# Softmax attention by pairs of heads: scores on two row groups, V as the weights, each head's products behind its own transposes

## The chip, the cores and the metric

One core of a Trainium2 chip runs the whole program. The metric is the device time of one execution in microseconds. Five engines run side by side, each taking its own instructions in the order in which they are written, and wait for each other through semaphores: TensorE (PE; its weight loads are shown as PEld), VectorE (DVE), ScalarE (ACT), GpSimd (POOL), and SyncE (SP), which issues the DMAs.

## The reference

Two transformer-like layers follow each other on 1024 tokens of width 1024, all in float32. Four heads of 64 dimensions each are used by every attention branch. What matters here are the softmax branches:

```python
# branch B: banded attention, window 128, with a sink      (SWA)
# branch A: compressed + selected + banded (window 512)    (CMP, SEL, WIN)
s = einsum(q, k) * Dh**-0.5 - slope[h] * distance        # masked
p = masked_softmax(s)                                     # per query row
o = einsum(p, v)
y_a = g0 * o_cmp + g1 * o_sel + g2 * o_win
# second layer: forgetting attention, causal               (FGT)
logits = einsum(q, k) * scale + c[query] - c[key]
o = einsum(softmax(logits), v)
```

Branch C is a stick-breaking attention and branch D a retention. Each branch's output is multiplied by `silu(z)` and goes through a merge product and an output product; the second layer has a convolution, a pooling, an output product, a feed-forward of width 4096 and a gate.

## The kernel before

Activations lie feature by feature: 128 features on the partitions, 1024 tokens along the free dimension. A dense product of a 128-wide block of output features runs in eight or ten **parts**; a part is one 128x128 weight chunk against 1024 tokens, as three float32r products (high x high, high x low, low x high), each on two halves of 512 tokens. So a part is six matmuls (line 659).

One list, `TIMELINE`, gives the order of all work, and each engine walks it and issues what is its own. `spread(dense, steps)` (line 110) lays the steps of an attention branch between the dense parts of another product, in proportion to `weight(ev)`. The SWA steps lie between the 80 parts of the merge product of branch D; the compressed attention (`cmp`), then SEL and WIN, between the 80 parts of the merge product of C; FGT between projection parts of the second layer, together with the convolution's taps on VectorE (`conv`).

A softmax **unit** `u` is one head and one block of 128 queries against `nb` blocks of 128 keys: 32 units each of SWA (1 or 2 blocks), SEL (1 to 8), WIN (1 to 5) and FGT (1 to 8), 468 blocks in all. Step `u` of `soft` does, in this order on TensorE: the products of unit `u-3` (line 858: P transposed as the weights, V's 64 columns moving, two passes per block in plain float32, into `ps7`), the transposes of unit `u-2` (line 836, into `ps6`, at most four at a time), and the scores of unit `u` (line 887: three float32r products on the 64 rows of its head, all keys of the unit in the two banks of `ps4`; a mask by a bf16 product with the identity where one is needed). VectorE adds the bias while it copies the scores to one of three ring buffers (line 1891, FGT 1887), takes the row maximum (line 1897), works out 1/denominator times the gate in two or three small steps (lines 1870 to 1877), and scales the product of unit `u-3` as it leaves `ps7` (lines 1852, 1857) into `ytok`, which is token by token. ScalarE takes the exponential with its row sum (line 1313) and copies the transposes out of `ps6` (line 1304). When a branch is done, 16 transposes (line 730) turn `ytok` to feature-major.

Of the kernel before, what the change touches and what calls it, by code (L numbers as in the profile page):

```python
# [6 lines left out]
ALU = mybir.AluOpType  # L7
# [88 lines left out]

def weight(ev):

    if ev[0] == "soft":
        u, first, n = ev[1:]  # L100
        return 1.5 + sum(0.5 * unit(v)[4] for v in (u, u - 2) if first <= v < first + n)
    if ev[0] == "stick" and ev[1] < NSTICK:
        return 1.0 + (HALF - stick_q0(ev[1])) / P
    return 5.0 if ev[0] == "pause" else 2.0
# [19 lines left out]
def unit(u):  # L124

    ph, r = ("SWA", "SEL", "WIN", "FGT")[u // 32], u % 32
    if ph == "FGT":
        h, i = r // NB, r % NB
    else:
        h, i = 2 * (r // 16) + r % 2, r % 16 // 2  # L130
    lo = {"SWA": max(0, i - 1), "SEL": 0, "WIN": max(0, i - 4), "FGT": 0}[ph]
    return ph, h, i, lo, i + 1 - lo

KTILE = [{"SWA": unit(u)[1] // 2, "SEL": 0, "WIN": 1, "FGT": unit(u)[1] // 2}[unit(u)[0]] for u in range(128)]
KSPLITS = [u for u in range(128) if u == 0 or (unit(u)[0], KTILE[u]) != (unit(u - 1)[0], KTILE[u - 1])]

QKEY = [(unit(u)[0], unit(u)[1] // 2, unit(u)[2]) for u in range(128)]
QFIRST = [u for u in range(128) if u == 0 or QKEY[u] != QKEY[u - 1]]  # L140
QLAST = [u - 1 for u in QFIRST[1:]] + [127]
QID = [int(np.searchsorted(QFIRST, u, side="right")) - 1 for u in range(128)]


def batches(u):
    return -(-unit(u)[4] // 4)

FAC_STEPS = [2 if unit(u)[0] == "FGT" else 3 for u in range(128)]  # L150
FAC_END = [int(v) for v in np.cumsum(FAC_STEPS)]
BATCH_END = [int(v) for v in np.cumsum([batches(u) for u in range(128)])]


NRET, NSTICK, NSWA, NSEL, NWIN, NFGT = NB, H * 12, 32, 32, 32, 32
U_SWA, U_SEL, U_WIN, U_FGT = 0, 32, 64, 96
# [14 lines left out]
def soft_events(first, n):  # L171
    out = []
    for u in range(first, first + n + 3):
        if u < first + n and u in KSPLITS:
            out.append(("ksplit", u))
        out.append(("soft", u, first, n))
    return out
# [51 lines left out]
def list_timeline():  # L229
# [3 lines left out]
    def z_events(br):  # L233
        ev = dense_part_events([br + "z0", br + "z1"])
        return ev + [("ytrans", br, 0), ("ytrans", br, 1)]
# [50 lines left out]
def number_tiles():  # L286

    g, tiles = 0, {}
    for ev in TIMELINE:
# [10 lines left out]
        elif ev[0] == "mix":  # L300
            tiles["yE0"] = g
            g += 2
# [2059 lines left out]
```

## Time and profile before

| | us |
|---|---|
| median of 3 runs | 2864.52 (2863.51 to 2866.34) |
| the profiled execution | 2866.92 |
| its span, first to last instruction | 2864.9 |
| TensorE busy in it | 2675.0 |
| VectorE, ScalarE, GpSimd busy | 923.5, 818.3, 873.8 |

The three busy times of the last line lie beside TensorE's; what counts is which of them TensorE waits for, and where. The granted TensorE clock (PEclk) is given as a share of 2.4 GHz; its lower level is 0.5.

### The profile page before, as it was taken

The page shows a single profiled execution, that of the slowest core. Times are in us where ns is not written, and L with a number is a line of the kernel's source. Part 1 is how long each engine was busy: PE and PEld are TensorE (multiplying, and loading weights), DVE is VectorE, ACT ScalarE, POOL GpSimd, SP SyncE. Part 2 cuts the span into 40 slices and gives each one's busy share as a digit, 9 for nine tenths or more (in the row PEclk, how much of TensorE's full clock was granted, in tenths as well). Part 3 has the DMA queues.
Part 4 walks back from the last instruction along what each step waited for, and adds up shares of the span by engine and source line. Part 5 has one row for each costly group of instructions (what it writes and reads, how often), then busy time and mean ns, then how long its engine had stood idle before and what let it go on. Part 6 is the DMA issues. An engine that isn't in the chain of part 4 may idle for free.

```text
span 2864.9 us, 30315 instructions
## 1 busy us (share of the span) xinstructions
PE 2675.0 (93%) x12580; PEld 2132.9 (74%) x12580; DVE 923.5 (32%) x1435; ACT 818.3 (29%) x1219; POOL 873.8 (31%) x492
## 2 busy tenths in 40 slices
PE   7799999999998999999998999698999999999896
PEld 5677778666686777787876777487888888888785
DVE  5213440233302544411147465504122222222423
ACT  4102441344322444422222333223211111111321
POOL 2112212444322111144632121234333232333633
PEclk8889999999998999999989999899999999999898
DMA  7001101100011000011212000120111111111111
GB/s 290 30 23 43 33 29 45 37 19 19 15 51 54 10 19 17 8 47 43 103 73 67 16 23 17 33 97 29 51 45 52 45 45 51 52 51 45 50 37 68
DMA packets 34440, 134.84 MB, mean 47 GB/s; under 512 B 3648, under 2 KB 4096, under 8 KB 32896
## 3 DMA queue, kind: packets, MB, share of 16 engines
q1 hardware_dynamic: 33984, 131.85, 13.3%
q8 instruction: 101, 1.65, 0.2%
q10 hardware_dynamic: 320, 1.05, 0.1%
q14 instruction: 35, 0.29, 0.0%
HBM read 123.45 MB, written 8.39 MB: 46 GB/s over the span
## 4 chain that ended last, share of the span: by engine, by line
PE 88%; DVE 5%; ACT 3%; POOL 2%; issue 2%; DMA 0%; POOLq 0%; SPq 0%; ACTq 0%; DVEq 0%
PE slot L659 55%; PE slot L705 12%; PE ps L887 4%; PE ps L858 3%; PE ps L836 2%; PE ps L737 2%; PE ps L920 1%; PE ps L911 1%; PE ps L924 1%; PE ps L937 1%; DVE cacc L2097 1%; PE ps L780 1%; POOL wlo L1500 1%; PE ps L763 1%; ACT zs L1226 0%
## 5 line engine op out<-in xcount | busy, mean ns | idle before, releaser
L659 PE MATMUL slot<-xhi,whi 128*128 128x512 f32 x2192 | 716.0, 408 | 57.6 <-ACT zs L1226 16.9
L659 PE MATMUL slot<-xlo,whi 128*128 128x512 f32 x2192 | 693.4, 398 | 0.0
L659 PE MATMUL slot<-xhi,wlo 128*128 128x512 f32 x2192 | 689.6, 396 | 0.0
L1500 POOL TENSOR_TENSOR wlo<-raw,whi 128x1024 fp32r<-128x1024 f32 (+1 forms) x169 | 429.0, 2539 | 835.1 <-ACT whi L1134 835.1
L659 PEld LDWEIGHTS slot<-xhi,whi 128*128 128x128 f32 x2192 | 406.5, 194 | 146.6 <-issue 65.3
L659 PEld LDWEIGHTS slot<-xlo,whi 128*128 128x128 f32 x2192 | 421.7, 192 | 92.2
L659 PEld LDWEIGHTS slot<-xhi,wlo 128*128 128x128 f32 x2192 | 421.3, 192 | 92.5
L1134 ACT ACTIVATE whi<-raw 128x1024 fp32r<-128x1024 f32 (+1 forms) x169 | 186.1, 1101 | 317.7 <-PE slot L705 174.1
L705 PE MATMUL slot<-uhi,whi 128*128 128x512 f32 x512 | 158.3, 390 | 0.0
L705 PE MATMUL slot<-ulo,whi 128*128 128x512 f32 x512 | 157.8, 389 | 0.0
L705 PE MATMUL slot<-uhi,wlo 128*128 128x512 f32 x512 | 157.6, 389 | 0.0
L1572 POOL TENSOR_TENSOR ulo<-tbuf,uhi 128x1024 fp32r<-128x1024 f32 x32 | 77.7, 2430 | 220.9 <-ACT uhi L1275 220.9
L858 PEld LDWEIGHTS ps<-brv,pbuf 128*128 128x128 f32 x936 | 128.2, 198 | 19.9 <-ACT cb L1372 5.8
L1799 DVE TENSOR_TENSOR mm<-slot,mm 128x1024 f32<-128x1024 f32 x56 | 68.6, 1224 | 229.3 <-PE slot L705 228.4
L1787 DVE SCALAR_TENSOR_TENSOR tbuf<-slot,tab 128x1024 f32<-128x1024 f32 x32 | 39.2, 1224 | 302.4 <-PE slot L659 302.3
L1304 ACT ACTIVATE pbuf<-ps 128x512 f32<-128x512 f32 (+3 forms) x176 | 79.5, 452 | 176.1 <-PE ps L836 174.6
L858 PE MATMUL ps<-brv,pbuf 128*128 128x64 f32 x936 | 123.7, 275 | 5.6 <-ACT cb L1372 3.3
L1558 POOL TENSOR_TENSOR mm<-mm,zs 128x1024 f32<-128x1024 f32 x24 | 58.1, 2421 | 210.3 <-DVE zs L1711 210.3
L1275 ACT ACTIVATE uhi<-tbuf 128x1024 fp32r<-128x1024 f32 x32 | 33.9, 1061 | 297.0 <-DVE tbuf L1790 297.0
L705 PEld LDWEIGHTS slot<-uhi,whi 128*128 128x128 f32 x512 | 95.5, 188 | 22.4 <-issue 3.0
L705 PEld LDWEIGHTS slot<-uhi,wlo 128*128 128x128 f32 x512 | 96.1, 188 | 20.2
L705 PEld LDWEIGHTS slot<-ulo,whi 128*128 128x128 f32 x512 | 96.1, 188 | 20.1
(315 smaller groups left out, 3079.1 us busy)
## 6 DMA issues: line engine op xcount, KB each, us to landing
raw<-wstream SPq DMA_DIRECT2D x129, 512.0 KB, 3.3
raw<-wstream SPq DMA_DIRECT2D x40, 640.0 KB, 3.9
ada<-wada SPq DMA_DIRECT2D x7, 1024.0 KB, 19.9
mm<-xT SPq DMA_DIRECT2D x2, 2048.0 KB, 9.8
ada<-wada SPq DMA_DIRECT2D x2, 2048.0 KB, 27.2
mm<-xT SPq DMA_DIRECT2D x8, 512.0 KB, 4.5
res_dram<-mm SPq DMA_DIRECT2D x8, 512.0 KB, 3.0
res<-res_dram SPq DMA_DIRECT2D x8, 512.0 KB, 6.7
```

The costliest lines, as they stand in the source:

```text
L659: o = mm_(outs[:, half * HALF:(half + 1) * HALF], w[b % 2][:, k_w, :], x[:, k_x, half * HALF:(half + 1) * HALF], start=first and j == 0, s ...
L705: o = mm_(slot[(g + t) % 2][:, half * HALF:(half + 1) * HALF], w[:, kc, t, :], x[:, kc, half * HALF:(half + 1) * HALF], start=kc == 0 and ...
L737: o = mm_(ps7[:, place * NB + tb:place * NB + tb + 1], src[:, tb * P:(tb + 1) * P], t_("ones", 0, 1), start=first and tb == 0, stop=last a ...
L836: o = nc.tensor.transpose(ps6[:, (c - 4 * bi) * P:(c - 4 * bi + 1) * P], sring[m % 3][:, c * P:(c + 1) * P], t_("ident"))
L858: o = mm_(ps7[:, 0:DH], ptr[:, c * P:(c + 1) * P], v, start=c == 0, stop=c == nb - 1)
L887: o = mm_(ps4[:, c0:c1], q_[r0:r0 + DH, :], k_[r0:r0 + DH, lo * P + c0:lo * P + c1], start=j == 0, stop=j == 2)
L1134: nc.scalar.activation(flat(whi[b % 2])[:, 0:n], (raw1 if b == 1 else raw)[:, 0:n], ACT.Copy).then_inc(w_hi, 1)
L1304: nc.scalar.activation(ptr[:, bi * HALF:bi * HALF + w], ps6[:, 0:w], ACT.Copy).then_inc(s_ptsb, 1)
L1500: tt(flat(wlo[b % 2])[:, 0:n], (raw1 if b == 1 else raw)[:, 0:n], flat(whi[b % 2])[:, 0:n].bitcast(F32), ALU.subtract).then_inc(w_lo, 1)
L1558: tt(mm[:, n, :], mm[:, n, :], zs[0][:], ALU.add).then_inc(sum_done, 1)
L1572: tt(ulo[:, n, :], tbuf[n % 2][:], uhi[:, n, :].bitcast(F32), ALU.subtract).then_inc(u_lo, 1)
L1799: v.tensor_tensor(mm[:, n, :], slot[gg % 2][:], mm[:, n, :], ALU.add).then_inc(slot_free[gg % 2], 1)
```

## The change

Two heads now go together. A **pair** `p` is one 128-query block of heads `2t` and `2t+1`: 64 pairs, 16 of each branch, with its query blocks outside SWA in the order 0, 7, 1, 6, 2, 5, 3, 4. A **piece** `c` of a pair is up to four key blocks.

```diff
+SOFT_WEIGHT = {"scores": 0.18, "turn_p": 0.12, "values": 0.18}
+QORDER = (0, 7, 1, 6, 2, 5, 3, 4)
 def soft_events(first, n):
+    def scores(p):
+        rows = [("row", p, a) for a in range(2)] if pair(p)[0] == "FGT" and pair(p)[2] == 0 else []
+        return rows + [ev for c in range(pieces(p)) for ev in (("scores", p, c), ("bias", p, c))]
+    def products(p):
+        return [ev for c in range(pieces(p)) for a in range(2)
+                for ev in (("turn_p", p, a, c), ("values", p, a, c))]
+    out += [("ksplit", first), ("qsplit", first), ("qsplit", first + 1)] + scores(first) + [("exp", first)]
+    for p in range(first, first + n):
+        this, ahead = products(p), []
+        if p + 1 < first + n:
+            ahead = scores(p + 1)
...
+        out.append(("factor", p))
+        out.append(this.pop(0))
+        while ahead:
+            step = 1 if ahead[0][0] == "row" else 2
+            out += ahead[:step]
+            ahead = ahead[step:]
+            if ahead and len(this) > 1:
+                out.append(this.pop(0))
+        out += this[:-1]
+        if p + 1 < first + n:
+            out.append(("exp", p + 1))
+        out.append(this[-1])
     def z_events(br):
+        return ev + [("ymul" if br in "BA" else "ytrans", br, n) for n in range(2)]
@@ TensorE @@
+            def scores(p, c):
+                pe.wait_ge(s_biased, 2 * (PIECE0[p] + c))
...
+                for j, (q_, k_) in enumerate(((q_h, k_h), (q_h, k_l), (q_l, k_h))):
+                    for a in range(2):
+                        r = slice(a * DH, a * DH + DH)
+                        o = mm_(psb[a][:, 0:w], q_[r, :], k_[r, c0:c0 + w], start=j == 0, stop=j == 2)
+            def turn_p(p, a, c):
+                pe.wait_ge(s_scaled, 2 * p + a + 1)
+                pe.wait_ge(s_ptsb, turn_index(p, a, c))
+                for j in range(n):
+                    o = nc.tensor.transpose(ps6[:, j * P:(j + 1) * P], ring[p % 2][:, a, (b0 + j) * P:(b0 + j + 1) * P],
+                                            t_("ident"))
+            def values(p, a, c):
+                pe.wait_ge(s_ptsb, turn_index(p, a, c) + 1)
...
+                for j in range(n):
+                    o = mm_(ps7[a * DH:a * DH + DH, 0:P], value_tile(p, a, b0 + j), ptr[:, a, j * P:(j + 1) * P],
+                            start=b0 + j == 0, stop=b0 + j == pair(p)[4] - 1)
@@ TensorE, retention @@
-                    if n >= 2:
-                        pe.wait_ge(r_st, n - 1)
+                    if n >= 1:
+                        pe.wait_ge(r_st, n)
@@ ScalarE @@
+            def exponentials(p):
+                act.wait_ge(s_negmax, p + 1)
+                for a in range(2):
...
+                    nc.scalar.activation(r, r, ACT.Exp, bias=nmx[:, at_:at_ + 1],
+                                         accum_out=den[:, at_:at_ + 1]).then_inc(s_exp, 1)
+            def turned_p(p, a, c):
+                act.wait_ge(s_pt, turn_index(p, a, c) + 1)
+                nc.scalar.activation(ptr[:, a, 0:w], ps6[:, 0:w], ACT.Copy).then_inc(s_ptsb, 1)
@@ VectorE @@
+            def bias(p, c):
+                dve.wait_ge(s_scores, PIECE0[p] + c + 1)
...
+                if c == pieces(p) - 1:
+                    dve.wait_ge(s_biased, 2 * PIECE0[p + 1])
+                    ins = v.tensor_reduce(nm, ring[p % 2][:, :, 0:nb * P], AX, ALU.max, negate=True)
+            def factor(p):
+                dve.wait_ge(s_exp, 2 * p + 2)
+                link(v.tensor_scalar(d, d, TINY, None, ALU.max))
+                link(v.reciprocal(f, d))
+                if ph in ("SEL", "WIN"):
+                    link(v.tensor_tensor(f, f, gates[:, i, g0:g0 + 4:3], ALU.mult))
+                for a in range(2):
+                    r = ring[p % 2][:, a, 0:nb * P]
+                    v.tensor_scalar(r, r, fac[:, at_ + a:at_ + a + 1], None, ALU.mult).then_inc(s_scaled, 1)
+            def outputs(p):
+                dve.wait_ge(s_out, 2 * PIECE0[p + 1])
+                    v.tensor_tensor(y, ps7[:, 0:P], y, ALU.add).then_inc(s_norm, 1)
```

The output `yfm` is feature-major from the start, so the 16 transposes after B, A and the second layer's attention fall away (`ymul` multiplies by `silu(z)` directly), and with them two copies on VectorE before the last projection. In the retention each head of a couple writes its own bank and TensorE no longer waits for itself between them. The compressed attention's last product also takes V as its weights. The two rows of FGT that hold the key's forgetting sum are made for both heads before the first scores of a pair, into two buffers.

**TensorE before**, at the end of SEL: `L858` the products of a unit of seven blocks, `L836` the transposes of one of eight blocks (four and four), `L887` the scores of a third, of one block, `L659` the dense part.

```order
L858 MATMUL ps<-brv,pbuf_76 128x64 x7
L836 MATMUL ps<-tab,pbuf_75 128x128 x4
L887 MATMUL ps<-khi,qp 128x128
L887 MATMUL ps<-brkl,qp 128x128
L887 MATMUL ps<-khi,qp 128x128
L836 MATMUL ps<-tab,pbuf_75 128x128 x4
L659 MATMUL slot<-xhi,whi_57 128x512 x2
L659 MATMUL slot<-xlo,whi_57 128x512 x2
L659 MATMUL slot<-xhi,wlo_59 128x512 x2
L858 MATMUL ps<-brv,pbuf_76 128x64 x8
```

Products, transposes and scores follow each other between two dense parts, and each belongs to another unit; the dense part and the scores stand between a unit's transposes and its products.

**TensorE after**, in WIN, from the first products of pair 34 (two blocks) to the first transposes of pair 35 (five blocks): `L698` is the dense part, `L918` the products (now 64 weight columns), `L905` the transposes, `L890` the scores, both heads of each of the three products (x2).

```order
L918 MATMUL ps<-ptr,brv 64x128 x2
L890 MATMUL ps<-khi,qp 128x128 x2
L890 MATMUL ps<-brkl,qp 128x128 x2
L890 MATMUL ps<-khi,qp 128x128 x2
L905 MATMUL ps<-tab,ring_80 128x128 x2
L698 MATMUL slot<-xhi,whi_58 128x512 x2
L698 MATMUL slot<-xlo,whi_58 128x512 x2
L698 MATMUL slot<-xhi,wlo_60 128x512 x2
L918 MATMUL ps<-ptr,brv 64x128 x2
L905 MATMUL ps<-tab,ring_81 128x128 x4
```

Between the last scores of pair 35 and its first transposes (`ring_81`) stand two transposes, one dense part and one group of products, all of pair 34.

**TensorE after**, a little ahead in WIN, the products of pair 33 (five blocks, `ring_81`) and the first transposes of pair 34 (`ring_80`):

```order
L905 MATMUL ps<-tab,ring_81 128x128 x4
L698 MATMUL slot<-xhi,whi_58 128x512 x2
L698 MATMUL slot<-xlo,whi_58 128x512 x2
L698 MATMUL slot<-xhi,wlo_60 128x512 x2
L918 MATMUL ps<-ptr,brv 64x128 x4
L905 MATMUL ps<-tab,ring_81 128x128
L918 MATMUL ps<-ptr,brv 64x128
L905 MATMUL ps<-tab,ring_81 128x128
L918 MATMUL ps<-ptr,brv 64x128
L905 MATMUL ps<-tab,ring_80 128x128 x2
```

Three of the four groups of products now stand directly behind the transposes that they need.

**VectorE after**, for one WIN pair of five blocks and the start of the next: `L1891` the bias, `L1898` the maximum over both heads, `L1929` the output of the pair before, `L1912` to `L1916` the factor, `L1919` the new scaling of P.

```order
L1891 SCALAR_TENSOR_TENSOR ring_81<-tab,ps 128x512 x2
L1891 SCALAR_TENSOR_TENSOR ring_81<-tab,ps 128x128 x2
L1898 TENSOR_REDUCE nmx<-ring_81 128x2
L1929 TENSOR_TENSOR yfm<-ps,yfm 128x128
L1912 TENSOR_SCALAR den<-den 128x2
L1913 RECIPROCAL fac<-den 128x2
L1916 TENSOR_TENSOR fac<-fac,gates 128x2
L1919 TENSOR_SCALAR ring_81<-ring_81,fac 128x640 x2
```

The factor and the scaling of P stand ahead of the transposes now; before, the factor was needed only when the product left `ps7`.

## Rows read from the trace of the kernel before

**Rows 1.** The page, busy time of the engines

```profile
PE 2675.0 (93%) x12580; PEld 2132.9 (74%) x12580; DVE 923.5 (32%) x1435; ACT 818.3 (29%) x1219; POOL 873.8 (31%) x492
```

**Rows 2.** Windows: us, busy PE, PEld, DVE, ACT, POOL (x instructions), PEclk, DMA share, GB/s

```profile
927.60:1220.00 292.40, 274.88 (x1510) 219.63 (x1511) 142.43 (x392) 134.30 (x284) 47.80 (x45) 0.94 0.05 15
882.00:927.60 45.60, 33.68 (x335) 28.18 (x335) 15.89 (x22) 10.21 (x14) 12.56 (x5) 0.80 0.06 18
265.00:455.00 190.00, 177.07 (x877) 142.28 (x877) 71.76 (x235) 82.79 (x182) 37.87 (x28) 0.97 0.10 33
1577.00:1789.00 212.00, 202.11 (x1051) 161.37 (x1052) 117.24 (x206) 72.22 (x159) 35.91 (x38) 0.94 0.06 18
```

**Rows 3.** Timeline around one full-window head: start us, us, instruction

```profile
1021.04 0.49 PE L887 MATMUL ps<-khi,qp 64*128 64x512 f32 x1
...
1021.38 0.39 PE L887 MATMUL ps<-brkl,qp 64*128 64x512 f32 x1
...
1021.61 0.46 PE L887 MATMUL ps<-khi,qp 64*128 64x512 f32 x2
...
1022.02 0.27 PE L887 MATMUL ps<-khi,qp 64*128 64x128 f32 x1
...
1022.22 0.74 PE L659 MATMUL slot<-xhi,whi 128*128 128x512 f32 x2
...
1022.79 0.63 PE L659 MATMUL slot<-xlo,whi 128*128 128x512 f32 x2
...
1023.71 1.00 PE L858 MATMUL ps<-brv,pbuf 128*128 128x64 f32 x8
...
1024.55 0.61 PE L836 MATMUL ps<-tab,sbuf 128*128 128x128 f32 x4
...
1025.09 0.49 PE L887 MATMUL ps<-khi,qp 64*128 64x512 f32 x1
```

**Rows 4.** Timeline, TensorE, products on 64 weight columns

```profile
143.98 0.45 PE L805 MATMUL ps<-dv,dt 128*64 128x64 f32 x8
144.36 0.73 PE L659 MATMUL slot<-xhi,whi 128*128 128x512 f32 x2
```

**Rows 5.** Timeline, TensorE, matmuls on two and on four row groups

```profile
897.54 4.02 PE L969 MATMUL ps<-kct,brq 64*128 64x32 f32 x64
...
919.36 2.01 PE L986 MATMUL ps<-vc,pbuf 32*128 32x64 f32 x64
```

**Rows 6.** Timeline, TensorE, plain fp32 with 384 columns moving

```profile
623.75 0.81 PE L924 MATMUL ps<-skl,tab 128*128 128x384 f32 x2
624.39 0.55 PE L937 MATMUL ps<-brv,ska 128*128 128x64 f32 x4
```

**Rows 7.** Timeline, hand-offs from TensorE to VectorE to ScalarE

```profile
1023.18 0.82 DVE L1897 TENSOR_REDUCE nmx<-pbuf 128x1 f32<-128x640 f32 x1
...
1024.04 0.83 ACT L1313 ACTIVATE pbuf<-pbuf,nmx 128x640 f32<-128x640 f32 x1 [2.23 <-DVE nmx L1897]
...
1024.87 0.29 ACT L1379 ACTIVATE qp<-brq 128x128 fp32r<-128x128 f32 x1
...
1025.25 0.60 ACT L1304 ACTIVATE pbuf<-ps 128x512 f32<-128x512 f32 x1
```

**Rows 8.** VectorE groups by shape, 920 to 1230 us: busy us, mean ns | idle

```profile
L1897 DVE TENSOR_REDUCE nmx<-sbuf 128x1 f32<-128x640 f32 x13 | 10.7, 820 | 0.0
...
L1891 DVE SCALAR_TENSOR_TENSOR sbuf<-tab,ps 128x512 f32<-128x512 f32 x5 | 3.4, 687 | 5.2 <-PE ps L887 5.2
```

**Rows 9.** Line 2095, VectorE: ns min/median/max, starts

```profile
L2095 DVE TENSOR_SCALAR cacc<-cu,vec x2: 732/738/745, 1517.4 to 1590.2; 128x1024 f32<-128x1024 f32 x2
```

**Rows 10.** ScalarE groups by shape, 920 to 1230 us

```profile
L1313 ACT ACT_TABLE_LOAD x7 | 9.0, 1283 | 0.1
...
L1304 ACT ACTIVATE pbuf<-ps 128x128 f32<-128x128 f32 x28 | 7.7, 276 | 24.0 <-PE ps L836 24.0
```

**Rows 11.** The chain of waits before the pool products: start us, us

```profile
1851.97 1.15 DVE pbuf L2177
...
1853.30 1.14 DVE pbuf L2177
...
1857.09 3.75 PE ps L1119 x4
```

More of the change, by code:

```diff
@@ L94, in last_part @@
     return ev[2] == PARTS[BLOCKS[ev[1]][0]] - 1
+SOFT_WEIGHT = {"scores": 0.18, "turn_p": 0.12, "values": 0.18}
 def weight(ev):
-    if ev[0] == "soft":
-        u, first, n = ev[1:]
-        return 1.5 + sum(0.5 * unit(v)[4] for v in (u, u - 2) if first <= v < first + n)
+    if ev[0] in SOFT_WEIGHT:
+        return SOFT_WEIGHT[ev[0]] * piece(ev[1], ev[-1])[1]
+    if ev[0] in ("bias", "exp", "factor", "qsplit", "ksplit"):
+        return 0.0
+    if ev[0] == "cmp":
+        return 1.0
     if ev[0] == "stick" and ev[1] < NSTICK:
         return 1.0 + (HALF - stick_q0(ev[1])) / P
-    return 5.0 if ev[0] == "pause" else 2.0
+    return {"pause": 2.5, "row": 0.7, "fprep": 1.0}.get(ev[0], 2.0)
 NTAPS_EARLY = 28
@@ L120, in spread, with pair, pieces, piece @@
     return out + steps[done:]
[L124 to L130, printed above, removed]
-    lo = {"SWA": max(0, i - 1), "SEL": 0, "WIN": max(0, i - 4), "FGT": 0}[ph]
[L132 to L156, printed above, removed]
+QORDER = (0, 7, 1, 6, 2, 5, 3, 4)
+def pair(p):
+    ph, r = ("SWA", "SEL", "WIN", "FGT")[p // 16], p % 16
+    t, i = r // 8, r % 8 if ph == "SWA" else QORDER[r % 8]
+    lo = {"SWA": max(0, i - 1), "SEL": 0, "WIN": max(0, i - 4), "FGT": 0}[ph]
+    return ph, t, i, lo, i + 1 - lo
+NPAIR = 64
+KTILE = [{"SWA": pair(p)[1], "SEL": 0, "WIN": 1, "FGT": pair(p)[1]}[pair(p)[0]] for p in range(NPAIR)]
+KSPLITS = [p for p in range(NPAIR) if p == 0 or (pair(p)[0], KTILE[p]) != (pair(p - 1)[0], KTILE[p - 1])]
+def pieces(p):
+    return -(-pair(p)[4] // 4)
+PIECE0 = [int(v) for v in np.cumsum([0] + [pieces(p) for p in range(NPAIR)])]
+def piece(p, c):
+    return 4 * c, min(4, pair(p)[4] - 4 * c)
+NRET, NSTICK, NSWA, NSEL, NWIN, NFGT = NB, H * 12, 16, 16, 16, 16
+U_SWA, U_SEL, U_WIN, U_FGT = 0, 16, 32, 48
 STICK = [(h, half, j) for h in range(H) for half in range(2) for j in range(4 * half + 3, -1, -1)]
@@ L172, in soft_events @@
     out = []
[L173 to L176, printed above, removed]
+    def scores(p):
[9 more added lines that the diff above has]
+            ahead = scores(p + 1)
+            if p + 1 in KSPLITS:
+                out.append(("ksplit", p + 1))
+        if p + 2 < first + n:
+            out.append(("qsplit", p + 2))
+        out.append(("factor", p))
[10 more added lines that the diff above has]
+        out.append(this[-1])
     return out
@@ new lines, in forget_row @@
+            def forget_row(p, a):
+                t = pair(p)[1]
+                if (t, a) == (0, 0):
+                    pe.wait_ge(f_ci, 1)
+                    wait_evacuated(pe, "Ef")
+                pe.wait_ge(s_biased, 2 * PIECE0[p])
+                pe.wait_ge(f_cb, 2 * t + a)
+                h = 2 * t + a
+                for half in range(2):
+                    o = mm_(psb[half], t_("ident")[0:4, h:h + 1].to_broadcast([4, P]),
+                            ct[0:4, half * HALF:(half + 1) * HALF], start=True, stop=True)
+                o.then_inc(f_bc, 1)
@@ L1107, in _ @@
                 elif ev[0] == "mix":
[L1109 to L1111 removed]
+                    pe.wait_ge(s_norm, NPAIR)
                     pe.wait_ge(m_pw_in, 2)
```

427 lines of the change are left out of this document (182 added, 245 removed).

## The prediction

> **What bounds the kernel now.** I read the page's busy times first: TensorE is busy for 2675 of 2864.9 us and no other engine for a third of the span [rows 1]. So a change counts where it adds or removes TensorE's time or makes it wait. Then the windows of the stretches that the change touches [rows 2]: SEL and WIN last 292.4 us with TensorE busy for 274.9 (idle 17.5), FGT 212 with 202.1 (idle 9.9), SWA 190 with 177.1 (idle 12.9), and the compressed attention ahead of SEL 45.6 with 33.7. VectorE and ScalarE are busy for less than half of SEL and WIN, so throughput of theirs binds nothing. The last reading is the timeline of one head [rows 3], for what each piece costs on TensorE. Let the reader see that products, transposes, scores and dense part start one behind the other with no wait: the order written out gives every result of the other engines a whole step to arrive.
>
> **Prices on TensorE, from starts.** A 512-column matmul of the scores or of a dense part takes 0.23 us (1021.38 to 1021.61; four in the 0.92 from 1022.79 to 1023.71) [rows 3]. Eight passes of the products take 0.84 to the first transpose, 0.11 each, and four transposes 0.33 plus the way into the scores [rows 3]. That way is 0.20 instead of 0.11 after the last transpose, and the first score matmul takes 0.34 (1021.04 to 1021.38) for 0.23: 0.20 for going from 128 rows to 64. Going back, 1022.02 to 1022.22 and then 0.57 for two matmuls (to 1022.79) for 0.46: again 0.20. The Trainium skill, TensorEngine Tiling (Array Packing), section Key Properties, says that changing the tiling mode drains TensorE; the trace agrees, with these 0.20. It speaks against this change, which adds a third mode.
>
> **The scores.** They take 132 matmuls of 512 columns in SEL and WIN and, counted from the list, 36 of 384, 36 of 256 and 84 of 128; at 0.45 ns a column and not below 0.11 each that is 49.9 us, in FGT 26, in SWA 11. Do two heads on rows 0 to 63 and 64 to 127 run at once? No row shows it at 512 columns. The nearest do at 32 and 64: 64 matmuls alternating over two row groups take 4.02 us, 63 ns each, and over four groups 2.01, 31 ns each, where a single one is 0.11 [rows 5, 3]. Bounds: nothing gained to half; I take half by these rows: -25, -13, -5.5, together **-43**.
>
> **The products.** The weights are now 64 columns and 128 move. Eight narrow loads and matmuls alternating over the two column halves take about 0.23 from first to last start [rows 4], so a narrow load is some 0.05. But a plain float32 pass of 384 columns takes 0.32 (two from 623.75 to 624.39) [rows 6], so 128 columns take 0.11: the pass costs what it did, only what sets it has changed. Gain **0**. The Trainium skill, TensorEngine Tiling (Array Packing), Performance Considerations, advises this swap for 64 or fewer moving columns, together with two column tiles at once. By it the sum would be 51 us lower (rival 5); the row of plain float32 decides for the sum.
>
> **The changes of tile.** Narrow to wide: 144.21 (the last of eight, 0.22 before their end at 144.43) to 144.36 is 0.15 for 0.05, then the first load is bare, 0.1 [rows 4]; wide to narrow about 0.15, since the bare load is half. I take 0.17 on the mean; bounds 0 and 0.20. Counted from the two orders, with a run of scores, masks, transposes, products or parts as one: 159 to 255 in SEL and WIN, 63 to 134 in FGT, 63 to 93 in SWA, 197 more: **+16, +12, +5**.
>
> **The new chain.** Before, a unit's transposes came two steps after its scores. Now they come in the next pair, and the factor and a scaling of P lie ahead of them. From the end of the last scores of a five-block pair to its first transpose: hand-off 0.1 (transposes end at 1025.16, the copy starts at 1025.25) [rows 3, 7]; bias of the one-block second piece twice, 0.5; maximum over 1280 columns 1.5 (0.82 for 640, 0.69 for 512: 1.04 ns a column) [rows 8]; two exponentials 1.8 (the next starts 0.83 after the first) [rows 7]; three small steps 0.6; scaling of 640 columns 0.5 (0.738 for 1024) [rows 9]; hand-offs 0.2. That is 5.2; by the same rows 6.0, 6.8 and 7.7 for six, seven and eight blocks. TensorE has in this time, by the order shown for pair 35, two transposes 0.2, a part 1.4, four passes 0.45 and three changes of tile 0.55: 2.6. So it waits 2.6. Over the sixteen large pairs of SEL and WIN (one part in between for fifteen, none for pair 33) the waits are 4.9, 3.6, 2.4, 1.2 twice in SEL and 3.8, 2.6, 1.6, 1.2, 2.4, 2.5, 1.6, 1.2 in WIN: **41**. Behind the waiting transposes all dense parts are queued; ScalarE and VectorE then wait for those.
>
> The small pairs' exponentials stand on ScalarE behind the large pair's last copy: copy end to first transpose 1.9 to 2.7, against the last products and sometimes a part: 15 us over fifteen pairs. A group of products directly behind its transposes waits for their end, hand-offs and the copy, 0.28 for 128 columns [rows 10] and 0.60 for 512 [rows 7], where it would need 0.2 to start: 0.5 to 0.8 more. There are 53 in SEL and WIN (22 of one block, 20 of four), **33**; 16 in FGT, 10; 2 in SWA. Eight second pieces of scores wait 1 us for the bias of the first, in the same banks: 8. The first pair has nothing between scores and transposes: 4, with a table load of 1.28 [rows 10]. SEL and WIN: 101. FGT has two parts where SEL has one: 16.5 for the large pairs, 4 for convolution taps on VectorE inside the chain, 5.5 for small pairs and the start, 10 above: 36. SWA has four parts in its chain of some 5: 12, for the start and the table loads of ScalarE.
>
> **The sum.** The new weights put 61 parts beside SEL and WIN instead of 68: 9.6 us go to the compressed attention, whose idle 11.9 takes about half, so 5 come back. SEL and WIN: 274.9 - 9.6 - 25 + 16 + 101 = 357, +65, and 5: **+70**. FGT: -9.9 - 13 + 12 + 36, and 4 less for the rows: **+21**. SWA: 5 of its idle go, -5.5, +5, +12: **+6.5**. The retention saves about 0.85 of paired scores and waits per step, eight times, hidden by nothing: -6; the bound is 0, if the earlier wait for VectorE shows. 48 transposes go, -5; two copies of 1.15 ahead of the pool products, which bound there [rows 11], -2.3; the compressed product -1: together **-14.5**. This makes +83. Two terms no row prices alone: dense evacuations and table loads falling into the new chains, between 0 and 45, I take **12**; and the clock. It was 0.94 where TensorE was busy 94% and 0.80 where it was busy 74% [rows 2]; SEL and WIN come to about 72%. At 0.80 its 257 us of work take 45 more; at 0.94 nothing. Half, since waits absorb part: **22**. So +117 on the profiled 2866.9, 2984; the median of the runs stood 2.4 below it: **2981**.
>
> **Rivals.** (1) The waits are hidden and the change pays: without the 149 us of waits and without the last two terms, +83 becomes -66, 2798. It speaks for it that VectorE and ScalarE are half idle; against it, the wait is one of latency and the rows give each link. It decides where the waits come to less than 66 us, under half of mine: 0.10 for any gain. (2) Half of the waits, because chains begin earlier than I let them or scalings and small steps overlap: 2981 - 75 - 17 = 2889; 0.17 for 2875 to 2935. (3) The clock falls by the whole 45, FGT's too, and the dense evacuations hit the chains: 3025 to 3100, 0.17. (4) The row groups don't run at once at 512 columns: +43, 3024; 0.05. (5) The products take half after all, on two column halves at once: 936 passes of 0.11 are 103 us, half of it back, 2930; 0.03, since the order never puts the two halves side by side. That is the swap of the Trainium skill's TensorEngine Tiling (Array Packing), Performance Considerations. My forecast, 2935 to 3025, has 0.45; no change, 0.03.
>
> **How the numbers follow.** The range 2875 to 3065 leaves out rival 1 and the upper half of 3. A measurement of this kernel tells 0.2% (6 us) from no change. Faster 0.10, same 0.03, slower 0.87.
>
> **What would show it.** In SEL and WIN, TensorE idle for some 100 us, most of it before transposes (waiting for the scaling on VectorE) and before products (waiting for ScalarE's copy); the stretch from first scores to last products at 340 to 375 us; two heads' score matmuls starting within some 10 ns; product passes of 0.11 with gaps of 0.15 to 0.2 around each group; PEclk below 0.94 there; retention, SWA and the stretch before the last projection nearly unchanged. It would be wrong if TensorE reached the transposes after their data: then its idle time stays at 20 us, and the saved scores show as time.

## The result: 6.7% slower

The changed kernel takes 3054.98 us (median of 4 runs, 3052.19 to 3056.78), the kernel before 2864.02 (4 runs, 2862.69 to 2866.34). The ratio is 1.0665, with a 95% interval of 1.0647 to 1.0683: 191 us more, where 117 were forecast. The page of the changed kernel, to be read against [rows 1]:

```profile
PE 2694.7 (88%) x12532; PEld 2077.1 (68%) x12532; DVE 945.0 (31%) x1288; ACT 808.1 (26%) x1203; POOL 868.0 (28%) x476
```

TensorE's share falls from 93% to 88%; the other engines' busy times moved by less than 3%. Where the time went is read from windows that begin and end at the same dense part in both kernels: the retention, SWA, the merge product of C (compressed attention, SEL and WIN), and FGT. Columns as in [rows 2]. Before:

```profile
139.80:236.70 96.90, 95.97 (x442) 74.82 (x441) 19.90 (x35) 7.88 (x8) 14.43 (x11) 0.84 0.07 22
260.90:430.30 169.40, 156.81 (x784) 125.42 (x785) 70.31 (x234) 81.18 (x181) 35.64 (x26) 0.97 0.09 30
878.40:1218.70 340.30, 308.85 (x1845) 247.71 (x1845) 160.73 (x414) 147.35 (x300) 61.67 (x50) 0.92 0.05 16
1563.10:1788.30 225.20, 207.04 (x1074) 163.97 (x1072) 130.50 (x214) 78.02 (x167) 40.33 (x41) 0.93 0.06 19
```

After:

```profile
140.60:224.20 83.60, 82.80 (x442) 64.81 (x441) 19.86 (x35) 7.88 (x8) 14.49 (x11) 0.92 0.08 26
248.40:458.10 209.70, 167.25 (x784) 116.61 (x784) 64.51 (x170) 78.99 (x181) 36.50 (x26) 0.92 0.08 24
906.80:1357.10 450.30, 324.54 (x1845) 229.68 (x1845) 173.60 (x351) 143.66 (x300) 62.74 (x50) 0.87 0.04 12
1699.80:1975.90 276.10, 219.95 (x1073) 152.41 (x1071) 145.57 (x198) 73.61 (x151) 32.70 (x25) 0.88 0.05 16
```

The four stretches make -13, +40, +110 and +51, together +188; the spans of the two profiled executions, from which the windows come, lie 186 us apart (2864.9 and 3050.5). Span less TensorE's busy time is its idle time: it rises by 30 us in SWA, 94 in C's merge and 38 in FGT, 162 in all. Its busy time rises too, by 10, 16 and 13, though the forecast had the same work 15 us shorter; the granted clock in the next-to-last columns falls from 0.97, 0.92 and 0.93 to 0.92, 0.87 and 0.88.

The waits of TensorE in SEL and WIN (957.5 to 1357.1); columns are the us in total, the times, and the longest:

```profile
PE ps L905 <- DVE ring L1919: 79.3, 29, 7.4
PE ps L918 <- ACT ptr L1341: 31.6, 55, 0.8
PE ps L890 <- DVE ring L1891: 7.4, 8, 1.6
```

The same view of SWA's stretch:

```profile
PE ps L905 <- DVE ring L1919: 24.0, 15, 3.4
PE ps L890 <- POOL qp L1625: 8.4, 1, 8.4
PE slot L698 <- ACT zs L1254: 8.2, 5, 2.3
```

And of FGT's:

```profile
PE ps L905 <- DVE ring L1919: 39.3, 15, 5.9
PE ps L918 <- ACT ptr L1341: 9.0, 16, 0.7
PE ps L890 <- DVE ring L1886: 7.9, 1, 7.9
```

`L905` are transposes that wait for the scaling of P, `L918` products that wait for the copy of their own transposes, `L890` second score pieces that wait for the bias of the first (in SWA, the first scores that wait for the split of the queries, 5.8 us before the change). The one such wait in FGT, 7.9 us, is for a bias that stood on VectorE behind four steps of another computation (1848.17 to 1854.93). One chain of a WIN pair of five blocks, whose last scores end at 1211.06 (timeline, TensorE left out up to its last row):

```profile
1211.10 0.49 DVE L1891 SCALAR_TENSOR_TENSOR ring<-tab,ps 128x128 f32<-128x128 f32 x2 [0.65 <-PE ps L890]
...
1211.62 1.49 DVE L1898 TENSOR_REDUCE nmx<-ring 128x2 f32<-128x1280 f32 x1
...
1213.14 0.83 ACT L1333 ACTIVATE ring<-ring,nmx 128x640 f32<-128x640 f32 x1 [1.23 <-DVE nmx L1898]
...
1213.97 0.81 ACT L1333 ACTIVATE ring<-ring,nmx 128x640 f32<-128x640 f32 x1
...
1214.90 0.17 DVE L1912 TENSOR_SCALAR den<-den 128x2 f32<-128x2 f32 x1 [1.17 <-ACT ring L1333]
...
1215.65 1.01 DVE L1919 TENSOR_SCALAR ring<-ring,fac 128x640 f32<-128x640 f32 x2
...
1216.26 0.65 PE L905 MATMUL ps<-tab,ring 128*128 128x128 f32 x4 [2.85 <-DVE ring L1919]
```

From 1211.06 to 1216.26 are 5.20 us, and TensorE had work for 2.35 of them. Such an undisturbed chain is what the forecast summed. Others are disturbed, as at the end of SEL:

```profile
1094.20 1.28 ACT L1254 ACT_TABLE_LOAD   x1
1095.49 1.02 ACT L1254 ACTIVATE zs<-slot 128x1024 f32<-128x1024 f32 x1
...
1096.62 1.22 DVE L1742 TENSOR_TENSOR zs<-slot,zs 128x1024 f32<-128x1024 f32 x1 [13.58 <-ACT zs L1254]
...
1097.92 2.34 POOL L1590 TENSOR_TENSOR mm<-mm,zs 128x1024 f32<-128x1024 f32 x1 [19.32 <-DVE zs L1742]
1097.96 2.32 DVE L1912 TENSOR_SCALAR den<-den 128x2 f32<-128x2 f32 x1
...
1101.13 0.69 PE L905 MATMUL ps<-tab,ring 128*128 128x128 f32 x2 [6.21 <-DVE ring L1919]
```

The exponentials had ended at 1094.2. Then a dense product's evacuation (the instructions that take its result out of its slot) went first: table load, sigmoid, VectorE's multiply, and at last a factor step of two columns that took 2.32 us instead of 0.17 while GpSimd's addition ran. TensorE waited 6.21. Two factor steps in SWA were held up in the same way, not by the addition but by GpSimd's split of the weights; the first:

```profile
311.22 2.92 POOL L1532 TENSOR_TENSOR wlo<-raw,whi 128x1280 fp32r<-128x1280 f32 x1 [0.69 <-ACT whi L1162]
311.41 2.75 DVE L1912 TENSOR_SCALAR den<-den 128x2 f32<-128x2 f32 x1
```

The second, at 410.08, took 2.75 too. TensorE waited 2.02 and 2.28 behind them.

### The profile page after: what moved, and what is told of

It is laid out like the page before. It is cut to its first block, busy times and chain, and to the rows that moved or that the text cites. A ratio compares the mean times of both kernels' runs of the same rounds, so it can differ in the third digit from the quotient of the medians.

```text
span 3050.5 us, 29871 instructions
## 1 busy us (share of the span) xinstructions
PE 2694.7 (88%) x12532; PEld 2077.1 (68%) x12532; DVE 945.0 (31%) x1288; ACT 808.1 (26%) x1203; POOL 868.0 (28%) x476
## 4 chain that ended last, share of the span: by engine, by line
PE 82%; DVE 9%; ACT 5%; issue 2%; POOL 1%; DMA 0%; POOLq 0%; SPq 0%; ACTq 0%; DVEq 0%
PE slot L698 52%; PE slot L744 11%; PE ps L918 3%; PE ps L905 2%; PE ps L890 2%; ACT ring L1333 2%; PE ps L776 1%; PE ps L957 1%; PE ps L948 1%; DVE nmx L1898 1%; PE ps L961 1%; DVE ring L1919 1%; PE ps L974 1%; ACT ptr L1341 1%; DVE ring L1891 1%
## 5 line engine op out<-in xcount | busy, mean ns | idle before, releaser
L698 PE MATMUL slot<-xhi,whi 128*128 128x512 f32 x2192 | 731.3, 416 | 56.5 <-ACT zs L1254 16.6
L698 PE MATMUL slot<-xlo,whi 128*128 128x512 f32 x2192 | 700.6, 402 | 0.0
L698 PE MATMUL slot<-xhi,wlo 128*128 128x512 f32 x2192 | 695.6, 399 | 0.0
L698 PEld LDWEIGHTS slot<-xhi,whi 128*128 128x128 f32 x2192 | 404.3, 195 | 155.5 <-issue 81.2
L698 PEld LDWEIGHTS slot<-xlo,whi 128*128 128x128 f32 x2192 | 426.6, 195 | 94.5
L698 PEld LDWEIGHTS slot<-xhi,wlo 128*128 128x128 f32 x2192 | 425.3, 194 | 94.8
L1341 ACT ACTIVATE ptr<-ps 128x256 f32<-128x256 f32 (+3 forms) x176 | 79.9, 454 | 533.9 <-PE ps L905 533.9
L905 PE MATMUL ps<-tab,ring 128*128 128x128 f32 x468 | 93.4, 305 | 142.7 <-DVE ring L1919 142.6
L918 PE MATMUL ps<-ptr,brv 128*64 128x128 f32 x936 | 148.9, 295 | 41.6 <-ACT ptr L1341 41.5
L905 PEld LDWEIGHTS ps<-tab,ring 128*128 128x128 f32 x468 | 57.5, 149 | 180.4 <-DVE ring L1919 164.0
L918 PEld LDWEIGHTS ps<-ptr,brv 128*64 128x64 f32 x936 | 104.9, 144 | 96.2 <-ACT ptr L1341 62.3
L1625 POOL TENSOR_TENSOR qp<-brq,qp 128x128 fp32r<-128x128 f32 x48 | 24.6, 513 | 375.9 <-ACT qp L1407 375.9
```

The source lines that it names most:

```text
L698: o = mm_(outs[:, half * HALF:(half + 1) * HALF], w[b % 2][:, k_w, :], x[:, k_x, half * HALF:(half + 1) * HALF], start=first and j == 0, s ...
L905: o = nc.tensor.transpose(ps6[:, j * P:(j + 1) * P], ring[p % 2][:, a, (b0 + j) * P:(b0 + j + 1) * P], t_("ident"))
L918: o = mm_(ps7[a * DH:a * DH + DH, 0:P], value_tile(p, a, b0 + j), ptr[:, a, j * P:(j + 1) * P], start=b0 + j == 0, stop=b0 + j == pair(p)[ ...
L1341: nc.scalar.activation(ptr[:, a, 0:w], ps6[:, 0:w], ACT.Copy).then_inc(s_ptsb, 1)
```

## The experiments

All times are medians; the kernel before stood at 2864.0 to 2865.6 in every comparison. "The changed kernel" is at 3055.

**1. Exponentials at once.** On ScalarE the exponentials of pair p+1 no longer stand behind pair p's copies.

```diff
-        out += this[:-1]
         if p + 1 < first + n:
             out.append(("exp", p + 1))
-        out.append(this[-1])
+        out += this
```

> Against the changed kernel (3055): ScalarE takes the exponentials of pair p+1 directly after the maximum, and no longer behind the copies of pair p's last transposes. If that place in ScalarE's queue is what makes the chain late (in SWA first transposes came 6.5 to 14.6 us after the scores, though bias, maximum, exponentials, factor and scaling take some 4), SWA's stretch falls from 210 by 15 to 25 us, and SEL and WIN lose some of the 1.5 to 2 us ahead of each small pair, but copies of the large pair now stand behind exponentials: between -15 and +5. Total about 3025. If the latency of the steps themselves is the cause, nothing changes: 3050 to 3060.

It took 3096.9, 42 more. SWA became 6 us shorter, SEL and WIN 37 longer and FGT 17. In SEL and WIN the waits for the scaling fell and those for the copies tripled:

```profile
PE ps L917 <- ACT ptr L1340: 91.1, 57, 7.2
PE ps L904 <- DVE ring L1918: 37.0, 21, 5.2
```

So the first theory fell. ScalarE stood still in front of a maximum that was not there yet (in SEL and WIN for 134 us where it had been 25), and the copies behind it were what TensorE needed next. The place of the exponentials moves the wait; it doesn't remove it.

**2. Transposes one group ahead.** T0 V0 T1 V1 becomes T0 T1 V0 T2 V1 ...

```diff
-        return [ev for c in range(pieces(p)) for a in range(2)
-                for ev in (("turn_p", p, a, c), ("values", p, a, c))]
+        groups = [(p, a, c) for c in range(pieces(p)) for a in range(2)]
+        out = [("turn_p",) + groups[0]]
+        for this, following in zip(groups, groups[1:]):
+            out += [("turn_p",) + following, ("values",) + this]
+        return out + [("values",) + groups[-1]]
```

> Against the changed kernel (3055): each group of products stands one group of transposes behind its own. If the 0.5 to 0.8 us ahead of each group of products (31 us in SEL and WIN, 9 in FGT) are the wait for the transposes and ScalarE's copy, they go, and the time falls by 30 to 40, to about 3020. If they only hide a wait that comes next (the scaling of the next pair's P), the idle time moves ahead of the transposes and the time falls by less than 10: 3045 to 3055.

3012.6: 42 less, a little over the first theory. But not where it was expected: SWA, with 2 such waits, gave 19, SEL and WIN only 17, FGT 10. In SEL and WIN:

```profile
PE ps L908 <- DVE ring L1922: 87.2, 29, 9.7
PE ps L893 <- DVE ring L1894: 9.3, 8, 1.7
PE ps L908 <- ACT ptr L1344: 1.4, 3, 0.8
```

The 31.6 us ahead of the products went, 8 of them turned up ahead of the transposes, and the clock there fell from 0.88 to 0.82. Over the three stretches TensorE's idle time fell by 41, its busy time by only 4. Both accounts held in part.

**3. All dense parts between scores and transposes**, three times as many for a large pair as for a small one, and the exponentials ahead of them on ScalarE (`gap` carries all the weight; scores, transposes and products carry none).

```diff
-        out += this[:-1]
...
-            out.append(("exp", p + 1))
-        out.append(this[-1])
+            out.append(("gap", p + 1))
+            cut = 0 if len(this) < 5 else 2
+            out += this[:cut] + [("exp", p + 1)] + this[cut:]
...
```

> Against the changed kernel (3055): all dense parts beside the softmax stand between the last scores of a pair and its transposes, three times as many at a pair of five to eight blocks as at one of one to four, and the exponentials stand ahead of them on ScalarE. If the waits come from the latency between scores and transposes (5.2 for five blocks, 7 to 7.7 for eight in the trace), four parts (5.6 us) cover most of it: idle time before transposes falls from 80 to some 25 in SEL and WIN, SWA's stretch from 210 to about 180, FGT's from 276 to 255, with fewer changes of tile: about 2945. If the clock or the load of dense evacuations in the chains is the cause, it stays above 3020.

3075.9, 21 more, where 110 less was expected. TensorE still waited at every pair. In SWA, five parts (7 us) after the scores and with the exponentials long done, VectorE shows why:

```profile
307.76 0.29 DVE L1936 COPY yfm<-ps 128x128 f32<-128x128 f32 x1 [9.63 <-PE ps L923]
307.97 0.15 DVE L1916 TENSOR_TENSOR den<-den,esk 128x2 f32<-128x2 f32 x1
308.16 0.17 DVE L1917 TENSOR_SCALAR den<-den 128x2 f32<-128x2 f32 x1
308.36 0.17 DVE L1918 RECIPROCAL fac<-den 128x2 f32<-128x2 f32 x1
308.56 0.62 DVE L1924 TENSOR_SCALAR ring<-ring,fac 128x256 f32<-128x256 f32 x2
```

VectorE was idle for 9.63 us, held by the output of pair p, which waits for p's last products. Only behind it come the factor and the scaling of p+1, and TensorE, done with those products, waits for all of it.

**4. The same with the factor ahead of the output.** One event moves on VectorE.

```diff
-        out.append(("factor", p))
+        if p == first:
+            out.append(("factor", p))
...
-            out += this[:cut] + [("exp", p + 1)] + this[cut:]
+            out += this[:cut] + [("exp", p + 1)] + this[cut:-1] + [("factor", p + 1), this[-1]]
```

> As the kernel with all parts between scores and transposes (3076), but on VectorE the factor and the scaling of pair p+1 come ahead of the output of pair p, not behind it. In that kernel the exponentials of SWA were done long before, and TensorE still waited 1.25 us at nearly every pair: the factor stood behind the output, which waits for the last products. If this place in VectorE's queue is the cause, the wait before transposes goes at most pairs, 1.2 us at some 50 of 64: -50 to -70, about 3015. If it is the exponentials' latency, less than -15.

2956.4: 120 less than experiment 3, twice the forecast. Windows of SWA, SEL with WIN, and FGT in experiment 3:

```profile
253.70:469.10 215.40, 172.36 (x784) 128.07 (x784) 61.69 (x170) 82.45 (x182) 36.43 (x26) 0.88 0.07 24
968.80:1373.50 404.70, 296.23 (x1469) 207.31 (x1467) 150.31 (x327) 131.02 (x283) 46.52 (x43) 0.84 0.03 10
1718.90:2004.60 285.70, 225.56 (x1074) 161.36 (x1072) 140.53 (x198) 73.35 (x151) 31.50 (x25) 0.86 0.05 15
```

And in this one:

```profile
248.80:435.40 186.60, 160.90 (x785) 120.41 (x785) 63.32 (x170) 81.83 (x182) 36.41 (x26) 0.94 0.08 27
933.60:1279.80 346.20, 270.50 (x1469) 189.70 (x1468) 158.25 (x327) 131.19 (x283) 47.10 (x43) 0.91 0.03 11
1623.30:1879.90 256.60, 213.80 (x1073) 153.75 (x1071) 143.22 (x198) 73.46 (x151) 32.11 (x25) 0.91 0.05 17
```

TensorE's idle time fell by 67 (17 + 33 + 17), as forecast. Its busy time for the same instructions fell by 49 (11 + 26 + 12), with the clock up by 0.05 to 0.07. Busy time times the granted clock printed beside it, an estimate of the same work at full clock, is 594 in the one and 592 in the other, so by this estimate the 49 us are the clock's. That second part was not in the expectation.

**5. One head's scores after the other's**, instead of in turns: the loop over `a` outside the loop over `j`.

> Against the changed kernel (3055): the three score products of the first head come before those of the second, so matmuls of two row groups no longer alternate. If two row groups run at once only when they alternate, the scores cost their full time again: +43 in all (25 in SEL and WIN, 13 in FGT, 5.5 in SWA), 3098, and most of it shows, since the scores stand ahead of every chain. If they never ran at once at 512 columns, nothing changes: 3055. If the scores lie beside the waits, between 0 and 15.

3053.4, no change; SEL and WIN 6 longer, FGT and SWA the same within 1 us. Not because the row groups don't overlap. The six matmuls of 512 columns of one group at the higher clock level, first in the changed kernel's timeline:

```profile
1229.77 0.50 PE L890 MATMUL ps<-khi,qp 64*128 64x512 f32 x2
1230.11 0.39 PE L890 MATMUL ps<-brkl,qp 64*128 64x512 f32 x2
1230.34 0.40 PE L890 MATMUL ps<-khi,qp 64*128 64x512 f32 x2
```

And in this kernel's:

```profile
1229.09 0.51 PE L890 MATMUL ps<-khi,qp 64*128 64x512 f32 x2
1229.43 0.40 PE L890 MATMUL ps<-brkl,qp 64*128 64x512 f32 x2
1229.66 0.40 PE L890 MATMUL ps<-khi,qp 64*128 64x512 f32 x2
```

Each row holds two matmuls, one of each head. They started within 4 ns of each other in the changed kernel and within 13 ns in this one, though here two other matmuls of the first head lie between them in the program. So the experiment didn't undo what it was to undo, and doesn't price the 43 us. What speaks for them are the starts: six matmuls of two heads take 0.57 us from the first start to the last (1229.77 to 1230.34), as three of one head did before (1021.04 to 1021.61 [rows 3]). The order of the two heads is free.

**6. The retention's edit alone**, put into the kernel before (two banks, no wait of TensorE for itself, the table's heads in the order 0, 2, 1, 3).

> Against the kernel before (2865): only the retention's edit, two heads of a couple on two banks with no wait of TensorE for itself between them. The stretch of the retention was 13 us shorter after the change, where 6 were forecast. If it is this edit, the kernel stands 11 to 15 below the kernel before: 2852. If half of it came from something else in the change, 2858 or more.

2854.5, ratio 0.9964 (0.9953 to 0.9976): 10 less. The stretch of the retention is 83.3, as in the changed kernel, 13.6 shorter; 4 us are lost again in stretches that the edit doesn't touch. The total lies between the two forecasts (11 to 15 less, or 6 at most); the stretch speaks for the first.

```profile
141.40:224.70 83.30, 82.70 (x442) 64.80 (x442) 18.27 (x35) 7.88 (x8) 14.48 (x11) 0.92 0.08 26
```

**7. No scaling of P**, but for one column.

```diff
-                    r = ring[p % 2][:, a, 0:nb * P]
+                    r = ring[p % 2][:, a, 0:1]
                     v.tensor_scalar(r, r, fac[:, at_ + a:at_ + a + 1], None, ALU.mult).then_inc(s_scaled, 1)
```

> Against the changed kernel (3055), leaving out the scaling of P but for its first column (the small steps of the factor stay), so each chain is 0.3 to 0.6 us shorter up to the first transposes, and 0.5 to 1.2 shorter on VectorE. If TensorE waits for the chain at about 50 of 64 pairs (SEL and WIN 27, FGT 13, SWA 15), 20 to 30 us go: 3030. If the chain has slack, nothing changes.

3027.7: 27 less (SWA 6, SEL and WIN 9, FGT 12), a seventh of the loss. Half of it is idle time of TensorE: 1 us in SWA, 10 in SEL and WIN, 3 in FGT. The other half is busy time, with the clock up by 0.04 in SWA and FGT. So the chains of SEL and WIN and of FGT have little slack; for SWA's chains this isn't shown.

**8. No sigmoid in the gate** of the merge products (`ACT.Sigmoid` to `ACT.Copy`).

> Against the changed kernel (3055), leaving out the sigmoid of the merge products' gate (a plain copy in its place), so that the two table loads of 1.28 us around each of them go, 8 pairs of loads in SWA and 7 in SEL and WIN. If they stand in the chains that TensorE waits for (at 1094.20 and 1097.96 in the trace a table load, the sigmoid of 1.02, VectorE's multiply of 1.22 come between the exponentials and the factor), SWA falls by 10 to 20 and SEL and WIN by 8 to 18: about 3030. If they lie in slack, as the forecast's small term says, less than 8 in all: 3048 to 3055.

3031.3: 24 less. The table loads in SEL and WIN with the compressed attention and in SWA fell from 16 to 1 each. SWA lost 13 and C's merge 6; the stick-breaking branch, whose merge has these loads too, lost 6. So dense evacuations in the chains do cost, mostly in SWA.

**9. No addition on GpSimd**, but for one column. The edit leaves out all 24 additions of the merged product, 7 of them beside SEL and WIN.

> Against the changed kernel (3055), leaving out all but one column of the addition of the merged product on GpSimd (2.35 us each, 7 in SEL and WIN, none in SWA and FGT). In the trace a factor step of 128x2 took 2.32 us instead of 0.17 while such an addition ran. If VectorE is held up by GpSimd there, some 2 us at 3 to 4 of the 7 go: SEL and WIN shorter by 5 to 10, SWA and FGT unchanged: 3047. If the long step is a matter of the record and not of the engine, nothing changes: 3055.

3049.8, but SEL and WIN took 399.8, as before: the 5 us came in other stretches, which the trace doesn't put down to one cause. The long step is real: in SEL and WIN its maximum fell from 2.32 to 0.41 and the waits for the scaling from 79.3 to 77.2. It happened at one of seven additions, not at three or four. The two long steps of SWA stayed (2.75 each, beside the split of the weights), which the expectation didn't count. What GpSimd's splits cost in the chains no experiment tested.

**10. Scores ahead.** The conclusions of 2 and 4 together, and the scores of p+1 ahead of p's first transposes. For a pair p+1 of two pieces behind a small pair p:

```diff
+        out += [ahead[0], T[0], ahead[1]]
+        if len(ahead) == 4:
+            out += [("gap", q, 2)] + ahead[2:]
+        if len(T) == 2:
+            out += [T[1], V[0], ("exp", q), ("gap", q), ("factor", q), V[1]]
```

> Against the changed kernel (3055): the scores of pair p+1 come ahead of pair p's first transposes, each group of transposes ahead of the products of the group before, the factor ahead of the last products, dense parts in front of the second score piece and, by the length of the chain, between scores and transposes. If the waits of the order in the four queues are what the change costs (119 us idle in SEL and WIN, 56 in FGT, 42 in SWA), three quarters of them go, and some of the clock comes back: SEL and WIN from 400 to 300, FGT to 230, SWA to 182, total about 2880. If the clock or the evacuations are the cause, above 2970. If the change of tiles were much dearer than 0.17, it would stay above 2930 though the waits go.

2882.7, 172 less than the changed kernel, 3 from the forecast. That it is so close is partly luck: SEL and WIN took 320 where 300 were forecast and SWA 193 for 182, FGT 211 for 230, in an execution 8 us above the median. FGT is 211.1 long, 14 shorter than before the change, with the clock at 0.97. SEL and WIN have 59 us of idle time left, and the waits that are left look like the one at 1094: table load, sigmoid, multiply, then the factor.

**11. The factor ahead of the evacuations.** On VectorE the factor and the scaling come directly behind the exponentials.

```diff
-            out += [T[1], V[0], ("exp", q), ("gap", q), ("factor", q), V[1]]
+            out += [T[1], V[0], ("exp", q), ("factor", q), ("gap", q), V[1]]
```

> As the kernel with the scores ahead (2883), but on VectorE the factor and the scaling come directly behind the exponentials, ahead of the dense parts between scores and transposes, so ahead of their evacuations too. In that kernel the largest waits (6.9, 5.6, 4.5) were each a table load, the gate's sigmoid, VectorE's multiply of 1.22 and a factor step of 2.1 beside GpSimd's addition, all ahead of the scaling. If VectorE's order is the cause, 4 to 6 us go at some 4 to 5 pairs of SEL and WIN and 1 to 2 at as many in SWA: -20 to -30, about 2857. If ScalarE's part (table load and sigmoid) or GpSimd's sets it, less than -8.

2858.1, ratio 0.9973 (0.9964 to 0.9982): 25 less, and 0.3% below the kernel before. SEL and WIN gave 26 and SWA 7 between the two profiled executions, of which that of experiment 10 was 8 us above its median.

**12. Parts dealt out one by one**, by the length of the next chain (`parts(n)` are n places for one part each):

```diff
+    def chain_parts(q, m):
+        if q < U_SEL:
+            return 4 if q % 4 else 3
+        if q >= U_FGT:
+            return 7 - m
+        return 5 - m if q < U_WIN else (2, 1, 1, 1)[m - 1]
...
+            out += [ahead[0], T[0], ahead[1]] + parts(1) + ahead[2:]
+        out += [T[1], V[0], ("exp", q), ("factor", q)]
+        if len(T) == 2:
+            out += parts(chain_parts(q, pair(p)[4])) + [V[1]]
```

> As the kernel with the scores ahead (2883), with the factor directly behind the exponentials, and the dense parts dealt out one by one: one between a pair's two first groups of transposes (0.6 to 0.8 us of wait at 26 pairs), the rest by the length of the next chain, five before the first scores of SWA (8.5 us of wait), the split of the keys not ahead of scores that wait for it (4.6). If the waits left over (60 in SEL and WIN, 30 in SWA) are of these kinds, half of them go: about 2835, below the kernel before (2864). If changes of tile or the clock hold the rest, it stays at 2860 or above.

2825.9, ratio 0.9865 (0.9851 to 0.988): 38 below the kernel before, 229 below the changed one, with the same instructions of the softmax. Of the 38, 10 are the retention's edit (experiment 6). Its windows of SWA, C's merge and FGT:

```profile
248.70:412.00 163.30, 155.23 (x785) 117.21 (x785) 62.73 (x170) 79.64 (x181) 36.77 (x26) 0.97 0.10 31
861.60:1188.30 326.70, 290.80 (x1844) 213.35 (x1844) 168.15 (x351) 142.43 (x300) 61.80 (x50) 0.95 0.05 16
1530.30:1746.80 216.50, 199.41 (x1073) 144.83 (x1071) 149.62 (x198) 73.54 (x151) 36.91 (x25) 0.94 0.06 20
```

All three are now shorter than before the change (169.4, 340.3, 225.2), by 28 together. The kernel before was not given such an order of its parts, so how much of the 28 belongs to the pairs and how much to the dealing was not tested.

## Why the prediction was right, and where its sizes were off

**Prices on TensorE: right.** Two heads' scores start within some 10 ns, and six of their matmuls take the time of three. Products pass at 0.11: eight of them and the change of tile take 1.02 us (1090.83 to 1091.85). The work of the sum without the clock was to be 15 less in the three softmax stretches (-25 + 16 - 1, -13 + 12 - 4, -5.5 + 5); experiment 12, with the same instructions and the clock at or above that of before, has 645 busy against 673, 27 less. Its order also has fewer changes of tile, 439 in the three stretches against 504 in the changed kernel (counted from the shapes in the traces), an estimated 11 us at 0.17, so 26 less were to be expected of it. Rivals 4 and 5 are out; rival 4 by the starts alone, since experiment 5 couldn't test it.

**The new chain: right.** Where nothing else stood in it, 5.20 for five blocks (5.2 forecast), 6.83 for seven (6.8), 7.65 for eight (7.7). The waits ahead of products are 31.6 and 9.0 (33 and 10), those of second pieces in SEL and WIN 7.4 (8).

**Waits before transposes: too small.** 79.3 in SEL and WIN, where 41 + 15 + 4 were forecast. Three pairs make some 14 of the 19 us between: 7.4, 6.2 and 7.0 us, where 4.9, 1 and 1.2 were forecast; at each something that is not of the softmax stood in the chain (a dense evacuation ahead of the bias; the one shown above; the split of WIN's keys, 1.04 on ScalarE and 3.06 on VectorE, between exponentials and factor). FGT's idle time rose by 38 where 26 were forecast. The step that failed worst is SWA's: "four parts in its chain of some 5: 12". But for the first its chains are 6.5 to 14.6 us long, for the exponentials stand behind copies whose transposes stand behind dense parts, table loads fall between, and at two pairs GpSimd's split of the weights holds the factor up for 2.75 us. Idle time rose by 30 where 7 were forecast. The term for dense evacuations and table loads, 12, was meant for this; over the three stretches idle time rose by 162, against 112 plus those 12. In two different orders, experiment 8 puts 19 of its 24 us on evacuations in these chains (13 in SWA, 6 in C's merge) and experiment 11 puts 25.

**The clock: right in SEL and WIN, left out elsewhere.** Half of 45, so 22, was taken for SEL and WIN alone, which came to a clock of 0.88 at 70% busy. Busy time in the three stretches rose by 39 where the work should have made -15: about 54 too much, of which 26 in C's merge, 18 in FGT and 11 in SWA. So the term was near its size where it was taken, and the 29 us of FGT (0.93 to 0.88) and SWA (0.97 to 0.92) were put at nothing. Busy time times the granted clock beside it, an estimate of the work at full clock, is 629 in the three stretches before and 630 after: some 40 of the 54 us are the clock's and some 15 are work. Experiment 4 shows that waits and clock can go together: 67 us fewer waits, the same instructions, 49 us less busy time and a clock higher by 0.05 to 0.07. They don't always: in experiment 2, 41 us of waits went and 4 of busy time.

**The sum.** Of the 74 us between 117 and 191, 38 are idle time beyond the two terms for it and 32 are busy time. Outside the three stretches the misses nearly cancel (the retention gave 7 more than forecast, the rest 5 less), and the medians lie 5 us further apart than the profiled executions. The large misses went the same way, so the measured time is inside the range but near its upper end.

**Rivals.** Rival 1 (hidden, 2798) was wrong for this order of the queues and nearly right for another: experiment 12 stands at 2826. Rival 3 named the two terms that were undersized, and the result lies inside its 3025 to 3100, not inside the likeliest case's 2935 to 3025. The retention was forecast at -6 and gave 13: the waits of TensorE for itself show as busy time (96.0 of 96.9) at a clock of 0.84; without them it is 0.92. The stretch before the last projection grew by 1.7 where -4 was forecast. Its traces show two additions that ate the saving: a run of 45 matmuls took 9.2 us at a clock of 0.66 where it had taken 6.4 at 1.00, and one VectorE step took 3.32 instead of 1.22 (from 2033.39) beside a split on GpSimd that had not been there before (2033.30 to 2035.63).

**What stays open.** The division of the 54 us into 40 of clock and 15 of work is an estimate from granted clocks; what the 15 are, dearer changes of tile or something else, was not tested. The second theory of experiment 2 is only partly settled: SWA gained 19 from an edit that touches 2 of its waits. There the waits of dense parts for the evacuation of their slot fell from 8.2 us to 0.3 and those of the transposes for the scaling from 24.0 to 17.6; why they did was not tested.

## What to carry to other kernels

Sum the chain, but then list for each engine in it what stands in its queue between two links: here the factor behind an output that waits for TensorE's last products, and behind an evacuation of quite another computation cost more than any instruction that the change added. Changing some queues without their partners (experiments 1 and 3) made it worse; with all of them in step, 6.7% slower turned into 1.3% faster, 0.3 points of it from the retention's edit. And look at the clock beside a wait of TensorE: where 67 us of idle time went in experiment 4, the clock gave another 49 back, though in experiment 2 the 41 us of idle time that went brought only 4.

## What the runs showed of the hardware

The two row groups overlap even when one head's three matmuls all stand ahead of the other's in the program: the pairs started within 13 ns (experiment 5). The Trainium skill, TensorEngine Tiling (Array Packing), section Key Properties, says that different tiles can load weights and multiply in parallel; the trace agrees. That the order in the program need not alternate for it is shown by the trace alone.

A VectorE step of 128x2 took 2.32 us instead of 0.17, from 1097.96 to 1100.28, while GpSimd's addition ran from 1097.92 to 1100.26; without the addition it took 0.17 (experiment 9). Not every VectorE instruction is held up so: a maximum over 1280 columns that ran from 1158.90, inside an addition (1158.55 to 1160.92), took its usual 1.49. The Trainium skill, SBUF — State Buffer, section SBUF: two separate sides, says that the two engines share a pair of ports, that only some VectorE operations need it (those in a two-port mode or with two inputs in SBUF), and that whichever of such an operation and GpSimd's comes first holds it for its whole instruction. By that rule the step ends with the addition, and the trace agrees to 0.02 us; in which mode the step ran no run shows.
